# Second expert routing: the two modulation products move from the wait for the choice to the wait for the gathered rows

## What was changed

In the second routing the two products now stand behind find, at the place where TensorE waits for the first gathered rows; their turns follow once VectorE has kept the gates of the chosen rows, and VectorE adds the bias behind the gates and no longer between the choice and the picks. The first routing (ctx true) keeps its order. Nothing else is changed: the same chunks go through the same slots.

```diff
--- before.py
+++ after.py
@@ -3101,9 +3101,9 @@
                 last.then_inc(rowed.handle, 1)
                 for i in range(6, len(halves)):
                     turn_half(i)
-                for i in range(MOD_OPEN[layer], part.n - late):
-                    part.step(pe, i)
-                if late:
+                if ctx:
+                    for i in range(MOD_OPEN[layer], part.n - 1):
+                        part.step(pe, i)
                     part.turn(pe, part.n - 2)
                 pe.wait_ge(placed.handle, placed.at(1))
                 for t in range(LT):
@@ -3115,6 +3115,12 @@
                 if ctx:
                     find("c", LT, tiles)
                     part.products(pe, part.n - 1)
+                else:
+                    for i in range(part.n):
+                        part.products(pe, i)
+                    pe.wait_ge(gates_kept.handle, gates_kept.at(1))
+                    for i in range(part.n):
+                        part.turn(pe, i)
 
                 def spread_rows(i):
                     s, j = scatters[i]
@@ -3262,8 +3268,6 @@
                 if ctx:
                     nc.vector.tensor_tensor(facts["c"][:, :, 2 + E:F], aff[:, 0:CT, C0:C0 + E], facts["c"][:, :, 2:2 + E], ALU.subtract)
                 nc.vector.tensor_tensor(facts["l"][:, :, 2 + E:F], aff[:, :, 0:E], facts["l"][:, :, 2:2 + E], ALU.subtract).then_inc(aff_split.handle, 1)
-                if not ctx:
-                    part.keep_columns(dve)
                 dve.wait_ge(core.routers_loaded.handle, 32)
                 dve.wait_ge(turned.handle, turned.at(1))
                 link(nc.vector.tensor_copy(at[:], pa[:, 0:LT * W].rearrange("p (t e) -> p t e", e=W)))
@@ -3281,6 +3285,8 @@
                         last = gates(gate_rows[64 * half:64 * half + 64, :].rearrange("p (j o) -> p o j", o=2)[:, odd, :],
                                      "l", slice(64 * odd, 64 * odd + 64), odd, F + 2, E // 2)
                 last.then_inc(gates_kept.handle, 1)
+                if not ctx:
+                    part.keep_columns(dve)
                 if ctx:
                     link(nc.vector.tensor_copy(near["c"][:], found_in["c"][:, 0:F * (E // 4)]))
                     for g in range(4):
```

## The program it belongs to

```python
mod_l = [m[:, None, :] for m in jnp.split(jax.nn.silu(c) @ ada_w[layer] + ada_b[layer], 6, axis=-1)]
...
h_l = rms_norm_2(lat, norm2_w[layer]) * (1.0 + mod_l[4]) + mod_l[3]
lat = lat + mod_l[5] * expert_choice_ffn(h_l, moe_router[layer], moe_w_gate[layer],
                                         moe_w_up[layer], moe_w_down[layer])

def expert_choice_ffn(h, router_w, w_gate, w_up, w_down):
    B, n, D = h.shape
    cap = EC_CAPACITY * n // N_EXPERTS
    aff = jax.nn.softmax((h @ router_w).astype(F32), axis=-1)
    gate, idx = lax.top_k(jnp.swapaxes(aff, 1, 2), cap)
    xe = jax.vmap(lambda hb, ib: hb[ib])(h, idx)
    a = jnp.einsum('becd,edf->becf', xe, w_gate)
    u = jnp.einsum('becd,edf->becf', xe, w_up)
    ye = jnp.einsum('becf,efd->becd', jax.nn.silu(a) * u, w_down) * gate[..., None].astype(h.dtype)
    return jax.vmap(lambda ib, yb: jnp.zeros((n, D), h.dtype).at[ib.reshape(-1)].add(yb.reshape(-1, D)))(idx, ye)
```

## Baseline

| | before |
|---|---|
| median of 3 runs | 2662.75 us |
| lowest and highest | 2660.42 and 2663.65 us |
| profiled execution | 2664.2 us |
| span in its trace | 2662.4 us |
| TensorE busy | 2478.3 us (93%) |
| VectorE, ScalarE busy | 1122.2 us (42%), 753.8 us (28%) |
| mean DMA rate | 214 GB/s, of 570.47 MB moved |

### Profiler output for the unedited kernel

One profiled execution on the slowest core, in us unless ns is written; L12 is line 12 of the kernel. 1 busy time (PEld: TensorE's weight loads), 2 busy tenths in 40 slices (PEclk: granted clock), 3 DMA queues, 4 the chain that ended last, 5 costly groups with the idle time before them and its releaser, 6 DMA issues. The chain is left out here.

```text
span 2662.4 us, 39210 instructions
## 1 busy us (share of the span) xinstructions
PE 2478.3 (93%) x16700; PEld 1543.9 (58%) x16700; DVE 1122.2 (42%) x2162; ACT 753.8 (28%) x1546; POOL 50.7 (2%) x65
## 2 busy tenths in 40 slices
PE   8989999999899999988899999997999969988887
PEld 7856888888677778755433334344767743322222
DVE  5455633333787878776200000002566442111113
ACT  4345433333532223213111111112357521111002
POOL 0000000000000000000200000000000010000000
PEclk9989999999899999988999999998999979999999
DMA  5231322222210101026899999996230469999996
GB/s 204 107 142 78 131 85 104 96 102 86 78 50 32 50 32 50 32 111 237 320 387 395 379 393 382 397 376 256 98 159 2 190 253 360 428 428 428 428 427 279
DMA packets 58101, 570.47 MB, mean 214 GB/s; under 512 B 6815, under 2 KB 15015, under 8 KB 24776
## 3 DMA queue, kind: packets, MB, share of 16 engines
q1 hardware_dynamic: 50904, 544.37, 51.2%
q0 software_dynamic: 5584, 18.35, 2.3%
q10 hardware_dynamic: 1440, 5.24, 0.5%
HBM read 554.84 MB, written 13.11 MB: 213 GB/s over the span
## 5 line engine op out<-in xcount | busy, mean ns | idle before, releaser
L2922 PE MATMUL moe_gate<-ring,moe_xe_l 128*32 128x512 f32 (+1 forms) x1240 | 192.6, 599 | 15.1 <-DMA ring<-in_moe_gu 11.2
L3851 DVE SCALAR_TENSOR_TENSOR moe_hidden<-moe_hidden,moe_gate_rows,moe_up 128x512 f32<-128x512 f32 x31 | 23.2, 747 | 402.1 <-ACT moe_hidden L3774 402.1
L2922 PE MATMUL moe_up<-ring,moe_xe_l 128*32 128x512 f32 (+1 forms) x1240 | 190.0, 594 | 0.0
L3879 DVE SCALAR_TENSOR_TENSOR residual<-experts_psc,mod,residual 128x512 f32<-128x512 f32 (+1 forms) x78 | 54.8, 708 | 307.3 <-PE experts_psc L3715 169.9
L3635 PE MATMUL experts_py_l<-ring,experts_turn_l 128*32 128x512 f32 (+1 forms) x1136 | 144.8, 607 | 3.2 <-DMA ring<-in_moe_down 2.5
L1019 DVE TENSOR_TENSOR mlp_w_lo<-ring,mlp_w_hi 128x512 fp32r<-128x512 f32 x144 | 96.8, 689 | 97.7 <-ACT mlp_w_hi L964 97.4
L964 ACT CAST mlp_w_hi<-ring 128x512 fp32r<-128x512 f32 x144 | 86.5, 618 | 123.1 <-PE mlp_acc L920 123.1
L3774 ACT ACTIVATE moe_hidden<-moe_gate 128x512 f32<-128x512 f32 x31 | 18.5, 598 | 362.4 <-PE moe_up L2922 362.4
L2922 PEld LDWEIGHTS moe_up<-ring,moe_xe_l 128*32 128x32 f32 (+1 forms) x1240 | 49.6, 115 | 108.2 <-issue 108.2
L2922 PEld LDWEIGHTS moe_gate<-ring,moe_xe_l 128*32 128x32 f32 (+1 forms) x1240 | 44.9, 115 | 97.2 <-issue 68.3
L918 PE MATMUL mlp_acc<-mlp_h_hi,mlp_w_hi 128*128 128x512 f32 x256 | 100.0, 391 | 0.0
(11 more groups left out here) (645 smaller groups left out, 5106.9 us busy)
## 6 DMA issues: line engine op xcount, KB each, us to landing
ring<-in_moe_gu SPq DMA_DIRECT2D x91, 2048.0 KB, 11.0
ring<-in_moe_down SPq DMA_DIRECT2D x45, 2048.0 KB, 10.1
ring<-in_ada_w SPq DMA_DIRECT2D x24, 2048.0 KB, 7.8
ahead_wide_early<-in_moe_gu SPq DMA_DIRECT2D x9, 2048.0 KB, 30.5
ahead_wide_high<-in_moe_gu SPq DMA_DIRECT2D x9, 2048.0 KB, 30.4
ahead_wide_low<-in_moe_gu SPq DMA_DIRECT2D x9, 2048.0 KB, 30.5
normed<-in_moe_gu SPq DMA_DIRECT2D x9, 2048.0 KB, 30.5
ring<-in_w_up SPq DMA_DIRECT2D x8, 2048.0 KB, 7.5
```

Source lines behind the costliest of these rows:

```text
L2922: last = core.nc.tensor.matmul(banks[m][at:at + n, :], xe_l[:, e, k, a:a + n], columns(2 * kk + m, FH * half, FH), start=(k == 0), stop=(k ...
```

## A guess before measuring

The prediction took VectorE's choice loop and row-number multiplications, and beneath them memory traffic, as bounds; 10 us lost transfer time less 6.5 us slack gave +3.5 us, 2666.0 us, between 2660.5 and 2671.5.

## Timing with the edit

Slower: a run takes 0.52% more time than it did.

The change made the kernel slower: 2678.62 us median of 7 runs (2675.55 to 2682.08) against 2663.65 us for 7 runs of the kernel before (2660.42 to 2671.01), a ratio of 1.0052 with a 95% interval of 1.0041 to 1.0063. The profiled execution took 2680.83 us, with a span of 2679.0 us; TensorE is busy for 2486.9 us (93%).

What follows compares the result with a forecast made beforehand.

Steps and rivals of the forecast that it cites:

- moving the products out of the wait for the choice saves nothing: Second routing: TensorE waits for VectorE's choice until 2171.64 us anyway, so taking the two products out saves nothing.
- each product takes up to 3.84 us at granted clock 0.50: At 2181 us, behind the row-number multiplications, the clock is likely still 0.50; one product takes up to 3.84 us.
- 4 forecast: Both products, with row copies and turns, hold TensorE until about 2191 us; the gather starts some 4 us later.
- the 3 us that a warmer clock was to return: Behind the moved products TensorE runs the gather on a warmer clock, estimated to return about 3 us.
- the DMA engines stand empty for about 10 us: Two expert loads leave at about 2185 and 2188 us; engines are empty from about 2174 to 2183.5, some 10 us lost.
- about +1 us on TensorE, hidden by the traffic: Gather some 4 us later, about 3 us returned by the clock: about +1 us, which memory traffic hides.
- the term of 6.5 us in the sum 10 - 6.5: Slack from 2206 to 2230 us, at 307 GB/s instead of 420: about 6.5 of 24 us unused, filled by delayed loads.

Runs made afterwards that it cites:

- the second trace of the change: The change profiled and measured once more, nothing altered: 2678.92 us against 2665.11 for the kernel before, ratio 1.0048 (1.0032 to 1.0064).

## Afterwards

### Why the prediction was wrong

The forecast was right in direction and in most of its steps, and wrong in size: +3.5 us was expected, 2666.0 us, at most 2671.5; the kernel took 2678.6 us, about 14 to 15 us more than before.

The main cause of the slowdown: the two expert loads of 2 MB that wait for the products' ring slots are now issued 2.6 us behind the first of GpSimd's eight gathers, and crowd them out. In 10 us with both in flight the loads moved 3.23 MB and the gathers 0.74 MB, where the gathers, nearly alone (the loads moved 0.25 MB), had moved 3.27 MB before; their median time to landing rose from 6.3 us to 18.1 and 21.0 us in two traces. TensorE then stood 4.11 and 10.05 us waiting for the rows of the third and fourth gather. With only the release of the slots made late, and the products where they were, the stretch from the routing to the end grew from 505.0 to 511.7 us. With the loads of the change held back until four gathers had landed, it shrank from 513.7 and 516.7 us to 509.4, and the kernel took 2670.7 us instead of 2678.9, beside 2665.1 for the kernel before: the collision is worth some 8 of the 14 us. The other 5.6 stay where the loads are later still, the first gather's transposition starts 2.4 us late, and TensorE waits 3.83 us for the second chunk.

Step by step:

- That moving the products out of the wait for the choice saves nothing was right: the choice ended 14.22 us into the stretch in both traces, and TensorE only waited longer for it (14.25 us instead of 7.79).
- That each product takes up to 3.84 us at granted clock 0.50 was right for the first (3.64 us), and the first gather's transposition started 4.5 us late against 4 forecast. In the second trace of the change the clock rose between the products and it was 2.3 us. Of the 3 us that a warmer clock was to return, about 1.8 came in either trace, so that TensorE was 2.7 and 0.6 us late after the first chunk, where +1 had been forecast. This term cost nothing that could be measured: with copies of the products put into the gathers' wait, and the loads left early, the time was 2665.2 us against 2664.8 (ratio 1.0004, 0.9992 to 1.0017).
- That the loads leave some 20 us later and the DMA engines stand empty for about 10 us was right: the first left 23 us later into the stretch, and the engines stood empty for 10.3 us. But this hole alone does not set the price. With the loads held back a further 7 us it was as large (the engines 0.54 busy over the 22 us around it, against 0.52 and 0.53), and the kernel took 2670.7 us against 2678.9 for the change.
- The failed step is "about +1 us on TensorE, hidden by the traffic", in both halves. The first half left out the collision: the forecast had the loads leave right behind the start of the gathers, and put no price on the two sharing the DMA engines. TensorE was 8.5 us late after the second chunk in one trace of the change, and 12.8 in the other.
- The second half, and with it the term of 6.5 us in the sum 10 - 6.5, took the low rate behind the routing (307 GB/s where 420 is the steady rate) for slack that a backlog fills. There the loads wait for slots that TensorE frees; when TensorE is late, they are late with it, and the low rate only moves: the change shows 294 GB/s over 20 us in the place that corresponds, so the 6.5 us did not come back. With 8.75 us of idle work put on TensorE there, and nothing else touched, the stretch grew by 7.1 us. In the change the load with which the steady traffic sets in came 8.6 us late, and the end 8.7 us. In the first 90 us of the stretch 28.9 and 27.0 MB were moved in the two traces of the change, where it had been 31.8 MB; at 420 GB/s that is an estimated 6.9 and 11.4 us that the end pays.

The Trainium skill's page "DMA: Bandwidth & Descriptors", section "Queues, rings and completion order", states that "each SDMA engine round-robins between the queue rows it has work for, at *packet* granularity". The trace agrees: while both queues had work, they moved 213 and 202 packets, nearly one for one. Whether what the profile counts as a packet is what the page calls one, no run here shows. A load's packet held 3.23 MB / 213 = 15.2 KB and a gather's 0.74 MB / 202 = 3.7 KB, so that turn by turn the loads took four fifths of the bytes.

What stays open: the two parts of the change, each by itself, do not add up to it. The late release alone cost 4.8 us (2669.6 against 2664.8, interval 1.3 to 7.7) and the copies of the products 0.4. With the release alone the two loads left together, 1.2 us ahead of the first gather, and every gather landed within 12.6 us; in the change they left behind it, the second 4.4 and 2.7 us after the first, and a gather took up to 22.0 us. That this order makes the change dearer was not tested.

The two traces of the change are 8.7 and 11.7 us longer in that stretch, 10.2 us on average, while the medians differ by about 14 us (2678.9 against 2665.1, interval 8.5 to 17 us). The part ahead of the stretch has the same instructions in all kernels and took 2157 to 2167 us in seven traces, so single profiles can't tell whether the rest is scatter there, or executions in which the gathers fared still worse.

### What to carry to other kernels

When a change moves a buffer's release, look at which transfers its load will then meet, and not only at whether the bytes fit: here gathers with packets of 3.7 KB lost against loads with packets of 15.2 KB, even though the first of them was issued 2.6 us ahead. Keep bulk loads clear of a gather that an engine waits for: ahead of it, as in the kernel before, or, if they can't be, held until it has landed, which won back some 8 of 14 us here. A low transfer rate is slack for a late transfer only if the transfers don't wait for slots that the late engine frees.

### What the runs showed of the hardware

- With a bulk load and a gather in flight on different queues, the DMA engines served about as many packets of each (213 and 202 in 10 us of one trace, 222 and 210 in the second trace of the change, 142 and 137 in 6 us of the run with only the release made late), so bytes went by packet size, about 4 to 1.
- TensorE's clock can differ between kernels at one and the same pause: behind 2 us without work ahead of the second expert, the first four multiplications took 1.92 us in the kernel before and 1.08 us where TensorE had been given extra work earlier (8.75 us in one run, the copies of the products in another). The granted clock over 6 us there was 0.72 before and 1.00 in the other two; the spot was worth 1.7 us in both.
